# A hybrid gMLP / S5 / mixture-of-experts step on one core: opening reordered, rotation tables after the first projection, and the SSM results read back by quarters

## What was changed

Nothing is computed differently. What moves:

- **Opening.** ACT and DVE take all nine x tiles first. Of the small work for the SSM tables, the copies out of PSUM stay early or go behind the tiles, the exponentials and the angle work go behind the ninth x tile and between the modulation tiles, and everything after it (`LP`, `bb`, `E`, `LR`) behind the scaling of `hT`. `E` is built last, after the low parts of the v weights. `LR` is made at its end, and POOL, which reads it, waits for it (`lr_done`).
- **SSM loop.** The second u group is multiplied before the loop; the groups of each later step move up by one. `g_columns(0)` goes into the normalisation of v, after its second tile.
- **POOL** issues the 8 small DMAs that place `wS`, the store of v and the 4 stores of the final states, which ACT issued.
- **Read back.** SP loads the first three quarters of y and the gate weights (now at a place of their own) in the last step, before the stores of steps 6 and 7; the last quarter follows these, and both tiles of output weights come behind it.
- **Gate.** PE starts the first four gate groups with three quarters and adds the last when it has landed. The six spreads stand behind gate groups 4, 6, 8, 10, 12 and 14, and ACT's copies with them.
- **Output.** The high and low parts of a token tile are made by halves (u half, then b half), and PE waits for each by itself. `m_high` and `m_low` of the first u half are made after gate group 13.

```diff
-        ytm = area("RD", 0, 2, 288)
+        ytm = [area("RT", 2048, 288), area("RA", 4608, 288)]
+        w_glu_at = area("RA", 5120, KG, 512)
...
-        U_OF_STEP = [(1,), (2, 3), (4,), (5,), (6,), (7, 8), (9,), (10, 11)]
+        U_OF_STEP = [(2,), (3,), (4,), (5,), (6,), (7, 8), (9,), (10, 11)]
...
             for s in range(PR // SB):
                 if s < 7:
                     sp.wait_ge(S["ada_used"], 5 + s)
                     load("ada", 5 + s)
+                if s == 7:
+                    sp.wait_ge(S["uu_ps"], 12)
+                    sp.wait_ge(S["y_out"], 16 * L * 6)
+                    for j in range(KG - 1):
+                        y_load(j)
+                    sp.dma_start(w_glu_at, cols(WSRC["glu"], 0)).then_inc(LDW[SLOT_OF["glu", 0]], 16)
                 if s:
                     y_store(s - 1)
-            sp.wait_ge(S["uu_ps"], 12)
+            y_store(7)
+            sp.wait_ge(S["y_last"], 16 * L * 2)
+            y_load(KG - 1)
             load("out", 0, wo_raw[0][:, :, :])
-            sp.wait_ge(S["y_out"], 16 * L * 7)
-            for j in range(KG - 1):
-                y_load(j)
-            y_store(7)
-            load("glu", 0, ring[:, 0, 0:4])
-            sp.wait_ge(S["y_out"], 16 * L * 8)
-            y_load(KG - 1)
...
             for t in range(NT):
                 a.activation(vn[:, t], vn[:, t], ACT.Identity, scale=st[:, 5, t:t + 1], bias=st[:, 3, t:t + 1]).then_inc(S["vn_mid"], 1)
+                if t == 1:
+                    g_columns(0)
             u_gelu(0)
-            g_columns(0)
+            u_gelu(1)
...
+            for n in range(4):
+                if n == 2:
+                    pe.wait_ge(S["mix_sb"], NT)
+                glu(n, 0, KG - 1)
+            pe.wait_ge(S["y_in_last"], 16)
+            for n in range(4):
+                glu(n, KG - 1, KG).then_inc(S["glu_ps"], 1)
+            pe.wait_ge(S["am_done"], 2)
             pe.wait_ge(S["fs_sb"], 1)
+            for n in range(4, 16):
+                pe.wait_ge(S["sig_sb"], n - 3)
+                glu(n, 0, KG).then_inc(S["glu_ps"], 1)
+                if n % 2 == 0:
+                    spread(n // 2 - 2, *SPREADS[n // 2 - 2], bc[:, n // 2 - 2])
...
-                    pe.wait_ge(S["ml_done"], t + 1)
                     for k in range(KD):
+                        if h == 0 and k % KG == 0:
+                            pe.wait_ge(S["ml_done"], 2 * t + k // KG + 1)
```

More of the change, by code:

```diff
@@ L588, in _ @@
             modulation_rows(2)
+            act.wait_ge(S["mg_in"], 2)
+            a.activation(sincos, angle, ACT.Sin).then_inc(S["dt_in"], 1)
             modulation_rows(3)
@@ L700, in _, with wide_rows @@
                 widen(bc[:, n], src, first)
-            for n in range(6):
+            def wide_rows(n):
                 act.wait_ge(S["bc_ps"], n + 1)
@@ L721, in _ @@
                     act.wait_ge(S["b_done"], n - 1)
-                a.activation(ytm[:, n % 2], B[4 + n % 4][:, 0:288], ACT.Sigmoid, bias=vecT[:, 64 + j:65 + j]).then_inc(S["sig_sb"], 1)
-                if n == 4:
-                    for h in range(2):
-                        arrived(act, ("out", h))
+                a.activation(ytm[n % 2], glu_bank(n)[:, 0:288], ACT.Sigmoid, bias=vecT[:, 64 + j:65 + j]).then_inc(S["sig_sb"], 1)
+                if n in (4, 8):
+                    arrived(act, ("out", n // 8))
                 if 4 <= n < 10:
                     wo_high(n - 4)
-            act.wait_ge(S["fs_out"], 64)
+                if n >= 4 and n % 2 == 0:
+                    wide_rows(n // 2 - 2)
+                if n == 13:
+                    m_high(0, 0)
             act.wait_ge(S["b_done"], 16)
-            m_high(0)
+            m_high(0, 1)
             wo_high(6)
             wo_high(7)
-            m_high(1)
+            act.wait_ge(S["fs_out"], 64)
+            for part in range(2):
+                m_high(1, part)
             def h2_columns(t):
@@ L749, in _ @@
                 if t + 2 < NT:
-                    m_high(t + 2)
+                    for part in range(2):
+                        m_high(t + 2, part)
             h2_columns(NT - 1)
@@ L1003, in _ @@
             g_turned(0)
+            u_columns(1)
             pe.wait_ge(S["u_in"], 16 * L)
@@ L1231, in _ @@
             v.tensor_copy(dtrow[0:PR], dtnat[0:PR].unsqueeze(2).to_broadcast([PR, 2, SS])).then_inc(S["dt_wide"], 1)
+            for t in range(NT):
+                x_normalised(t)
+                if t:
+                    x_columns(t - 1)
+            x_columns(NT - 1)
             dve.wait_ge(S["cond_t"], 1)
@@ L1486, in _ @@
                     wo_low(n - 4)
-            m_low(0)
+                if n == 13:
+                    m_low(0, 0)
+            m_low(0, 1)
             wo_low(6)
             wo_low(7)
-            m_low(1)
+            for part in range(2):
+                m_low(1, part)
             dve.wait_ge(S["ld_xres"], 32)
@@ L1514, in _ @@
                 if t + 2 < NT:
-                    m_low(t + 2)
+                    for part in range(2):
+                        m_low(t + 2, part)
             def low_parts(i, *slots):
```

233 lines of the change are left out of this document (99 added, 134 removed).

## What the kernel has to compute

```python
mod = silu(c) @ w_ada + b_ada              # 6 x 1024, for the prompt and each sample group
h = rmsnorm(x, g_mix) * (1 + scale_m) + shift_m
proj = h @ w_in                            # u (512) | v (512) | ub (512)
a_out = gelu(u) * (w_s @ normalised(gelu(v)) + b_s)       # gMLP, v_rows is an output
y, h_re, h_im = s5(ub)                     # complex diagonal SSM, final states are outputs
y = gelu(y);  b_out = y * sigmoid(y @ w_glu + b_glu)      # the gate projection
x = x + gate_m * (concat(a_out, b_out) @ w_out)
h2 = rmsnorm(x, g_ffn) * (1 + scale_f) + shift_f
x = x + gate_f * moe(h2)                   # 16 experts, top 2
y_out = rmsnorm(x, g_final)
```

## Baseline

| | |
|---|---|
| median of 3 runs | 1106.68 us (1105.59 to 1106.81) |
| profiled execution | 1105.49 us, of which the span of its instructions is 1103.8 us |
| up to the first ub product | 0 to 62.4 us |
| ub, table and v products | 62.4 to 182.7 us |
| SSM loop, from its first input product | 194.8 to 317.7 us |
| to the first gate product | 317.7 to 339.1 us |
| gate groups | 339.1 to 372.1 us |
| first output product | 376.1 us |
| output products and the rest | to 1103.8 us |

### Its profile

The page is one execution under the profiler, slowest core; times in us unless marked ns, Lnnn a source line. Parts: engine busy times, 40 slices in busy tenths (PEclk is TensorE's granted clock), DMA queues, the critical chain, the costliest instruction groups (busy, mean ns, idle before and its releaser), DMA issues.

```text
span 1103.8 us, 16529 instructions
## 1 busy us (share of the span) xinstructions
PE 990.1 (90%) x5626; PEld 817.6 (74%) x5626; DVE 750.8 (68%) x1334; ACT 519.5 (47%) x838; POOL 129.1 (12%) x161
## 2 busy tenths in 40 slices
PE   2689998999988899994399999999999999999965
PEld 2445686566666688884399999999999999999822
DVE  4886034777633554445888888888888888888538
ACT  5541234111134322224157666766776676667333
POOL 6000002222100100000101101111111111110051
PEclk9889999899999999995599999999999999999978
DMA  9630395255548870018179999999988999999176
GB/s 306 251 128 26 125 112 107 77 174 175 175 146 340 178 155 39 39 63 262 30 218 268 283 277 268 269 271 266 268 268 261 275 267 265 259 266 268 57 268 261
DMA packets 205648, 221.10 MB, mean 200 GB/s; under 512 B 13269, under 2 KB 161724, under 8 KB 205596
## 3 DMA queue, kind: packets, MB, share of 16 engines
q1 hardware_dynamic: 185804, 161.46, 50.6%
q0 software_dynamic: 9616, 32.15, 11.2%
q10 hardware_dynamic: 10192, 27.00, 6.5%
HBM read 182.76 MB, written 36.61 MB: 199 GB/s over the span
## 4 chain that ended last, share of the span: by engine, by line
PE 55%; DVE 19%; issue 12%; ACT 7%; DMA 3%; ACTq 1%; SPq 1%; DVEq 1%; POOL 0%; POOLq 0%
PE bank L913 6%; PE bank L947 5%; DVE arena L1635 5%; DVE arena L1207 5%; DVE w_lo L1207 4%; PE bank L1087 3%; PE bank L1088 3%; PE bank L1089 3%; PE bank L1055 3%; PE bank L1141 3%; PE bank L1131 2%; PE bank L1166 2%; PE bank L1168 2%; PE bank L1167 2%; DVE he_h L1207 2%
## 5 line engine op out<-in xcount | busy, mean ns | idle before, releaser
L1141 PE MATMUL bank<-x_hl,w_hi 128*128 128x384 f32 x1088 | 312.2, 360 | 2.2 <-DVE x_hl L1207 2.2
L1142 PE MATMUL bank<-x_hl,w_lo 128*128 128x192 f32 x1088 | 273.2, 251 | 0.0
L1207 DVE TENSOR_TENSOR w_lo<-w_raw,w_hi 128x1024 fp32r<-128x1024 f32 x204 | 243.9, 1217 | 35.2 <-ACT w_hi L767 35.1
L767 ACT CAST w_hi<-w_raw 128x1024 fp32r<-128x1024 f32 x204 | 209.5, 1051 | 1.9 <-DVE arena L1207 1.8
L1142 PEld LDWEIGHTS bank<-x_hl,w_lo 128*128 128x128 f32 x1088 | 208.8, 192 | 0.6
L1141 PEld LDWEIGHTS bank<-x_hl,w_hi 128*128 128x128 f32 x1088 | 205.3, 189 | 3.1 <-issue 2.5
L1207 DVE TENSOR_TENSOR arena<-arena 128x512 f32<-128x512 f32 (+12 forms) x263 | 129.9, 496 | 39.8 <-ACT arena L722 30.8
L1207 DVE TENSOR_TENSOR arena<-bank,arena 128x512 f32<-128x512 f32 (+1 forms) x70 | 45.7, 682 | 93.1 <-PE bank L1089 46.0
L1635 DVE TENSOR_REDUCE arena<-bank 128x192 f32<-128x384 f32 x136 | 75.0, 551 | 17.6 <-PE bank L1142 17.6
L494 POOL DMA_DIRECT2D idx<-list_scratch x17 | 11.8, 694 | 528.2 <-PEq L1185 345.4
L913 PE MATMUL bank<-arena 128*128 128x384 f32 x192 | 64.2, 498 | 3.2 <-ACT arena L593 3.2
(11 more groups left out here) (299 smaller groups left out, 1569.3 us busy)
## 6 DMA issues: line engine op xcount, KB each, us to landing
w_raw<-in_w_gate_dram SPq DMA_DIRECT2D x68, 512.0 KB, 6.4
w_raw<-in_w_up_dram SPq DMA_DIRECT2D x68, 512.0 KB, 6.0
w_raw<-in_w_down_dram SPq DMA_DIRECT2D x68, 512.0 KB, 3.6
arena<-in_w_ada_dram SPq DMA_DIRECT2D x12, 2048.0 KB, 8.1
expert_rows<-arena ACTq DMA_DIRECT2D x17, 512.0 KB, 7.2
expert_rows<-arena POOLq DMA_DIRECT2D x1, 8448.0 KB, 48.7
h_scratch<-arena ACTq DMA_DIRECT2D x9, 512.0 KB, 3.1
out_dram<-arena SPq DMA_DIRECT2D x9, 512.0 KB, 4.3
```

What stands on the lines that cost most here:

```text
L767: a.copy(w_hi[n], w_raw[n]).then_inc(S["hi_done"], 1)
L1141: T.matmul(o[:, 0:2 * BN], w_h, x_hl[:, k].rearrange("p r n -> p (r n)"), start=first, stop=False)
L1142: return T.matmul(o[:, 0:BN], w_l, x_hl[:, k, 0], start=False, stop=last)
L1207: return v.tensor_tensor(o, a, b, op)
```

## On the chip

New time over old: 0.9666, so faster.

The changed kernel takes 1070.38 us (median of 4 runs, 1067.19 to 1070.80), the kernel before 1106.74: ratio 0.9666, 95% interval 0.9646 to 0.9687. The profiled execution took 1070.8 us, its span is 1069.1 us at a mean granted clock of 0.959 (before: 1103.8 us, 0.951). The forecast was 1070.2 us, range 1066 to 1079.

What follows compares the result with a forecast made beforehand. PE was taken as busy in loop and gate, so only its idle times in the opening and between loop and gate were reachable. Gains 11.9 + 7.4 + 11.7 + 5.5 = 36.5 gave 1069.0, or 1070.2 us against the median; range 1066 to 1079.

Steps and rivals of the forecast that it cites:

- Opening: Up to the first ub product: that product moves from 62.40 to 50.5 us, a gain of 11.9 us.
- chain 43.4, data 43.7, I take the data: Opening: PE could start the fourth modulation at 43.4 us, its weights land at 43.7, so the data sets the start.
- x chain ends the opening: Rival, opening: slower x tiles or PE turning at low clock start the fourth modulation 3 us later; 1073 us, chance 0.13.
- DVE's moved work: Opening, behind the scaling: at most 25.6 us of moved DVE work fits under 33.19 us of idle time; cost 0.
- ub and v stages: Between the first ub product and the loop: nothing changed but the halves, products back to back, carried over unmoved.
- Loop entry: Start of the SSM loop: 8.7 us of idle time and low clock go, 1.3 us of new waits come; gain 7.4.
- Read back and gate: Last gelu to gate end: earlier stores and y quarters end the gate at 360.4, not 372.1; gain 11.7, 6.5 paid for spreads.
- First output products: Behind the gate: the u half is prepared under it and the clock stays up, 5.9 us instead of 11.5; gain 5.5.
- Behind them: After the first output products: nothing changed but the halves, so that part is carried over unmoved.
- ACT in the gate: Rival, gate: ACT becomes the bound, waiting for output weights that land 9 us late; 4 us lost, 1074 us, chance 0.10.
- old latency: Rival, read back: the last y stores keep their 9.16 us, the gate ends 7 us later; 1077 us, chance 0.10.
- slow side: Rival, ub products: the clock stays at 1.2 GHz through them, slower than before; 1134 us, chance 0.02.

Runs made afterwards that it cites:

- again: The changed kernel measured once more with no edit: 1068.24 us, ratio 0.9651.
- experiment 5: The changed kernel with the DMA issues of diagonal weights, final states and v_new back on ACT: 1076.36 us, ratio 0.9723.
- experiment 6: The changed kernel with the output product waiting for the low part of a whole tile of m, not its first half: 1073.16 us, ratio 0.9696.
- i_warm: The changed kernel with unused matmuls in PE's idle stretches of the opening: 1066.1 us, ratio 0.9639.
- i_all: The changed kernel with unused matmuls in the opening and behind the output products, and the first spread in PE's wait for the last quarter: 1060.76 us, ratio 0.9581.
- experiment 4: The changed kernel with the first 2 MB load of output weights issued ahead of the last eight y stores: 1075.8 us, ratio 0.9734.

## Looking back

### Why the prediction was right, and where it was not

- **Opening, forecast 11.9, measured 10.95** (8.1 to 11.0 over the executions). The step "chain 43.4, data 43.7, I take the data" was right for the profiled execution: the modulation was released by the DMA, though in only three of seven executions. The tile landed 0.8 us later than the 43.7 taken from the earlier trace rows. The x chain was quicker than forecast: last copy at 28.07, not 31. What the step missed is the clock. The 3.62 us a step of the earlier trace rows are a step at full clock, 1.9 us of products, 0.6 for ACT's copy and 1.06 of turning; PE in the kernel before, with its granted clock in the last row:

```profile
51.91 1.92 PE L843 MATMUL bank<-arena,early 128*32 128x512 f32 x16
54.54 1.06 PE L849 MATMUL bank<-sel,arena 128*128 128x9 f32 x8 [0.70 <-ACT arena L552]
52.00:54.00 2.00, 1.83 (x16) 0.33 (x16) 1.79 (x7) 0.10 (x1) 0.00 (x0) 1.00 0.98 343
```

I carried that number over as if it were fixed. In the new opening PE falls to half clock between the same kind of waits, and a step then takes up to 6.2 us (39.85 to 46.01 in `again`). Why waits of 0.70 us left the clock full before the change and not after it, no run settles. The rival "x chain ends the opening" was priced at 3 us later for the fourth modulation. The size came close in `again` (first ub product at 54.28 against 50.5), but by way of the modulations, not of x. It was in part covered by "or PE turns at low clock".
- **DVE's moved work, forecast cost 0 with 33.19 us of cover:** right, 17.10 us are left.
- **ub and v stages,** forecast unmoved: the lead falls from 11.0 to 10.4, since the ub products take 64.3 instead of 63.7 us. They start at low clock in both kernels, and here stay there some 1 us longer.
- **Loop entry, forecast 7.4:** measured 17.8 - 10.4 = 7.4, and 7.7 when undone. The stall of 1.0 was 1.12, the reload 0.1 where I took 0.3.
- **Read back and gate, forecast 11.7:** measured 30.2 - 17.8 = 12.4. The mis-sized term is the spread, 0.87 instead of 1.09: 6 x 0.22 = 1.3 us. The 1.09 of the earlier trace rows is the busy time of a group that stands alone; in a row with other products its end overlaps the next start, and from start to start it is 0.87 (in the profile after, 315.13 and 1.04 us, the next product at 316.00). The last quarter came 0.4 us later than forecast (311.14 + 17.75 = 328.9 against 328.4 in the time of before). The reason given was incomplete: besides the stores' queue, the eight small copies of ACT held PE's ninth mix, hidden behind the wait for y before the change, and not hidden once that wait is gone (experiment 5).
- **First output products, forecast 5.5:** 35.2 - 30.2 = 5.0. Of these 3.4 are the earlier start (376.1 - 371.7 before, 342.5 - 341.5 now) and 1.6 the shorter products (116.2 and 114.6 us). Undone by whole tiles of m it is 5.0 again, but as 2.2 and 2.8, since the preparation under the gate stays there (experiment 6).
- **Behind them,** forecast nothing: 0.5 given back in the profiled executions, within the spread of that stretch.

Sum: 10.95 - 0.6 + 7.4 + 12.4 + 5.0 - 0.5 = 34.7, the difference of the spans; forecast 36.5, so the terms together fell short by 1.8. Against the medians the difference is 36.4, 1.7 more: the profiled run of before lies 1.25 us under its median, that of after 0.42 over its own. That the number came out within 0.2 us is therefore in part luck: terms were off by 1.0, 0.6, 0.7 and twice 0.5 with both signs, what they lacked in sum was made up by where the profiled runs lie among the others, and one execution is worth 3 us of clock in the opening.

Of the rivals, ACT in the gate did not come up (a third of the stage free, no wait of PE for a sigmoid). The old latency appears only when the 2 MB load is put back in front, at 5.7 us and not 7. The clock did return within some 5 us of ub products (0.50 from 52 to 56 us, 0.92 from 56 to 60 in the profile after), so the slow side had no place here.

### What to carry to other kernels

Where short products stand between waits, take their duration at both clock levels and work out the bound for each; the same program can be bound by a DMA in one execution and by its own matmuls in the next. If PE must wait there anyway, unused matmuls in the wait are cheap and gave 2 to 4 us in the opening and 3 to 5 us behind the output products, as long as they end before the data lands. What must land soon goes into its queue ahead of the large loads, and a small DMA issued late can hold a matmul that nobody counted.

### What the runs showed of the hardware

- 16 instructions of a modulation take 1.92 us at full clock and up to 3.64 at half. With waits of 0.4 to 1.8 us between them, PE was at half clock in stretches of all the executions without added work, and in none of `i_warm` and `i_all` from 32 us to the end of the ub products. Such waits do not always bring it: in the kernel before the clock was 1.00 through waits of 0.70 us between 48 and 58 us.
- After a wait of 2.77 us the output products took 2.8 us more, with a granted clock of 0.55 in their first 6.9 us (experiment 6). After 4.05 us, in the kernel before, they took 1.6 more, and after 0.64 us the clock stayed at 1.00.
- One 2 MB load ahead in SP's queue made the last of 8 stores of 36 KB land 6.24 us behind its issue instead of 1.81 (experiment 4).
- The stretch of 610 us behind the output products, unchanged, differed by up to 3.8 us between profiled executions.
